# A hybrid decoder layer on 8 cores: five panel slots, four w2 slots, a ring of 8 KB high halves, and half panels of both tiles in turn

### What is the reference?

```python
mods = (silu(c) @ w_ada + b_ada)            # 9 x 1024
(sh1, sc1, gt1, sh2, sc2, gt2, sh3, sc3, gt3) = split(mods, 9)

u = h * (1 + sc1) + sh1
f = (silu(u @ ffn1_w1) * (u @ ffn1_w3)) @ ffn1_w2
h = layer_norm(ALPHA * h + 0.5 * (1 + gt1) * f, ln1_g, ln1_b)

u = h * (1 + sc2) + sh2
z = u @ w_in + b_in                          # 1280 columns: q, k, v, pool input
a = sliding_window_attention(rope(q), rope(k), v, sinks)
m = multiscale_pool(p, w_pool, pool_scale)
y = concatenate([a, m]) @ w_out + b_out
h = layer_norm(ALPHA * h + (1 + gt2) * y, ln2_g, ln2_b)

u = h * (1 + sc3) + sh3
f = (silu(u @ ffn2_w1) * (u @ ffn2_w3)) @ ffn2_w2
h = layer_norm(ALPHA * h + 0.5 * (1 + gt3) * f, ln3_g, ln3_b)
```

### Which lines change?

The buffers are laid out anew: five raw slots in place of six, four w2 slots in place of two, and one ring of six 8 KB high parts (half a panel or one w2 block each) in place of two whole panels and two w2 blocks. The loads get a new order. In the first feed-forward TensorE takes the first half of a panel for both tiles, then the second half for both, and the down products come a block later. In the opening panels 0 and 1 accumulate side by side, two k at a time, as the conditioning sums come; matmuls without use (`stay_busy`) stand in the gaps; ScalarE makes the rounded input that VectorE made. High and low parts are made 4 k at a time. GpSimd issues b_in, w_pool and window earlier. The diff, cut to its core:

```diff
-    order = [("ada", 0), ("ada", 1), ("ada", 2), ("w", 0), ("ada", 3), ("w", 1), ("w2", 0), ("w", 2), ("w2", 1)]
-    for b in BUSY:
-        ahead = [("ada", a) for a in ADA_AHEAD.get(b + 1, ())]
-        order += ahead[:1] + [("w2", b + 1), ("w", b + 2)] + ahead[1:]
-    order += [("ada", ADA_LAST), ("w", ZA), ("w2", BLOCKS - 1), ("w", ZB), ("w", ZC)] + [("ada", a) for a in ADA_MIX]
-    order += [("wo", 0), ("wo", 1)] + [("w", w) for w in range(G0, G0 + 3)] + [("w2", BLOCKS), ("w2", BLOCKS + 1)]
-    order += [("w", G0 + b) for b in range(3, 7)]
+    order = [("ada", 0), ("w", 0), ("ada", 1), ("w", 1), ("ada", 2), ("ada", 3), ("w", 2), ("w2", 0), ("w2", 1), ("w", 3)]
+    for b in range(FIRST + 1, BLOCKS - 1):
+        ahead = [("ada", a) for a in ADA_AHEAD.get(b, ())]
+        order += ahead[:1] + [("w2", b - 1), ("w", b + 1)] + ahead[1:]
+    order += [("w2", BLOCKS - 2), ("ada", ADA_LAST), ("w", ZA), ("w2", BLOCKS - 1), ("w", ZB), ("w", ZC)]
+    order += [("ada", a) for a in ADA_MIX[:2]] + [("wo", 0), ("wo", 1), ("ada", ADA_MIX[2])]
+    order += [("w", G0), ("w", G0 + 1), ("w2", BLOCKS), ("w2", BLOCKS + 1)]
     for b in range(2, BLOCKS):
-        order += [("w2", BLOCKS + b)] + ([("w", G0 + b + 5)] if b + 5 < BLOCKS else [])
+        order += [("w", G0 + b)] + ([("w2", BLOCKS + b)] if b < BLOCKS - 1 else [])
...
-RAW, HIGH = 6, 2
+RAW, HIGH, W2 = 5, 6, 4
...
+OPENING, ROUND = (0, 1, 2, 3, 4, 0, 2), (4, 1, 3, 0, 2)
+SLOT = [OPENING[n] if n < len(OPENING) else ROUND[(n - len(OPENING)) % RAW] for n in range(len(STREAM))]
+BEFORE = [max((m for m in range(n) if SLOT[m] == SLOT[n]), default=None) for n in range(len(STREAM))]
...
-    high = [at(f"high{s}", [P, KC, H], f32r) for s in range(HIGH)]
+    high = [at(f"high{s}", [P, KC // 2, H], f32r) for s in range(HIGH)]
+    high_w2 = [at(f"high_w2{s}", [P, 2, D], f32r, high_at + s * KC * H * 2) for s in range(HIGH)]
...
# SyncE: the wait of a load
-                if n >= RAW:
-                    sp.wait_ge(*used(n - RAW))
+                if BEFORE[n] is not None:
+                    sp.wait_ge(*used(BEFORE[n]))
...
-                if v == BLOCKS:
+                if BLOCKS <= v < BLOCKS + W2:
                     sp.wait_ge(pv_done, 2)
-                elif v >= 2 and v != BLOCKS + 1:
-                    sp.wait_ge(*w2_used(v - 2))
+                elif v >= W2:
+                    sp.wait_ge(*w2_used(v - W2))
...
# GpSimd
+            pool.wait_ge(*w2_used(BLOCKS - 4))
+            rows(b_in[:, :], "b_in", mix_in)
+            pool.dma_start(w_pool[:, :, :], t["w_pool"]).then_inc(mix_in, 16)
+            pool.wait_ge(*w2_used(BLOCKS - 3))
+            pool.dma_start(window[:, :, :, :], t["window"]).then_inc(mix_in, 16)
             power(0)
-
-            pool.wait_ge(*w2_used(BLOCKS - 1))
-            rows(b_in[:, :], "b_in", mix_in)
...
# TensorE: opening and first feed-forward
+            def both(i, half):
+                for tile in (PREV, OWN):
+                    up(2 * i + tile, half * KC // 2, (half + 1) * KC // 2)
...
-            for q in range(EARLY):
-                for tile in range(2):
-                    mm = panel_product(bank(tile), 0, tile, 2 * q, 2 * q + 2, U1, per=1, first=tile == PREV)
+            landed(pe, PLACE["w", 0])
+            stay_busy(5, 3)
+            chunk(0, 0)
+            chunk(0, 1)
+            stay_busy(5, 3)
+            chunk(0, 2)
+            chunk(0, 3)
+            stay_busy(2, 3)
+            for k in range(KC // 2):
+                chunk(1, k)
+            stay_busy(3, UP)
+            for k in range(KC // 2, KC):
+                for i in range(FIRST):
+                    chunk(i, k)
+            both(FIRST, 0)
             gated_transposes(0)
-            for e in range(2, E2):
-                up(e, 0, 4)
-                gated_transposes(e - 1)
...
-                up(e, 4, KC)
-                if e == 2:
-                    down(0)
-                down(e - 1)
+            gated_transposes(1)
+            both(FIRST, 1)
+            gated_transposes(2)
+            gated_transposes(3)
+            for e in range(2 * FIRST):
+                down(e)
+            for i in range(FIRST + 1, BLOCKS - 2):
+                both(i, 0)
+                gated_transposes(2 * i - 2)
+                gated_transposes(2 * i - 1)
+                both(i, 1)
+                down(2 * i - 2)
...
+                down(2 * i - 1)
...
# VectorE: a block of the first feed-forward
-                gate_product(2 * i)
-                low_part(dve, i + 1, 0, 2)
-                for a, g in sums[:n // 4]:
+                for a, g in sums[:n // 3]:
                     ada(a, g, g + 1)
-                gated_low(2 * i)
+                gated_low(2 * i - 2)
+                gated_low(2 * i - 1)
+                low_part(dve, i + 1, 0, 2)
...
+                gate_product(2 * i)
+                low_part(dve, i + 1, 2, 4)
                 gate_product(2 * i + 1)
-                low_part(dve, i + 1, 2, 4)
+                w2_low(i)
...
```

More of the change, by code:

```diff
@@ L42 @@
 E2 = len(GATINGS)
-BUSY = range(1, BLOCKS - 2)
+FIRST = 2
+BUSY = range(FIRST + 1, BLOCKS - 2)
 GROUPS = H // P
@@ L105, with highs, high_slots @@
 PLACE = {what: n for n, what in enumerate(STREAM)}
-QUARTERED = 6
+OPENING, ROUND = (0, 1, 2, 3, 4, 0, 2), (4, 1, 3, 0, 2)
+SLOT = [OPENING[n] if n < len(OPENING) else ROUND[(n - len(OPENING)) % RAW] for n in range(len(STREAM))]
+USE = [SLOT[:n].count(SLOT[n]) for n in range(len(STREAM))]
+BEFORE = [max((m for m in range(n) if SLOT[m] == SLOT[n]), default=None) for n in range(len(STREAM))]
+def highs():
+    items = [("w", b, half) for b in range(FIRST + 1) for half in range(2)] + [("w2", 0), ("w2", 1)]
+    for b in range(FIRST + 1, BLOCKS):
+        items += [("w", b, 0), ("w", b, 1), ("w2", b - 1)]
+    items += [("w2", BLOCKS - 1)] + [("w", z, half) for z in (ZA, ZB) for half in range(2)] + [("w", ZC, 0)]
+    items += [("w", G0, 0), ("w", G0, 1)]
+    for b in range(1, BLOCKS):
+        items += [("w", G0 + b, 0), ("w", G0 + b, 1), ("w2", BLOCKS + b - 1)]
+    return items + [("w2", 2 * BLOCKS - 1)]
+HIGHS = highs()
+LAST_W2 = HIGHS.index(("w2", BLOCKS - 1))
+def high_slots():
+    slots = list(range(HIGH))
+    for n in range(HIGH, len(HIGHS)):
+        if n == LAST_W2:
+            slots.append(slots[HIGHS.index(("w2", BLOCKS - 3))])
+        elif LAST_W2 < n <= LAST_W2 + 2:
+            slots.append(slots[HIGHS.index(("w", BLOCKS - 2, n - LAST_W2 - 1))])
+        else:
+            slots.append(slots[n - HIGH])
+    return slots
+HIGH_SLOT = high_slots()
+HIGH_OF = {what: n for n, what in enumerate(HIGHS)}
+HIGH_BEFORE = [max((m for m in range(n) if HIGH_SLOT[m] == HIGH_SLOT[n]), default=None) for n in range(len(HIGHS))]
 V_BADA, V_G1, V_B1, V_G2, V_B2, V_BOUT, V_PS = 0, 72, 80, 88, 96, 104, 112
@@ L154, in layer @@
     c_one = tmp[0:1, :]
-    g3_row, b3_row = (piece[(len(STREAM) - RAW) % RAW][:, i] for i in range(2))
+    g3_row, b3_row = (piece[SLOT[len(STREAM) - RAW]][:, i] for i in range(2))
     gated = at("gated", [P, 2, 2 * P], f32)
@@ L186, in layer @@
     q_t = at("q_t", [P, PER_KV, P], f32)
-    k_t = at("k_t", [P, 2, P], f32)
[L188 to L195, removed]
+    probs = at("probs", [P, 2, PER_KV, P], f32)
+    diff_t = at("diff_t", [P, 4, P], f32)
+    assert cur[0] == over + 3 * 2 * D * 4
+    b_in = at("b_in", [P, IN_W], f32)
+    w_pool = at("w_pool", [P, 4, P], f32)
+    k_t = at("k_t", [P, 2, P], f32)
+    assert cur[0] == end <= nc.sbuf_usable_end, (cur[0], nc.sbuf_usable_end)
     ident = tables[:, T_ID:T_ID + P]
@@ L253, in panel_used, with high_used @@
             return up_done, E2 + w - G0 + 1
+        def high_used(n):
+            what = HIGHS[n]
+            if what[0] == "w2":
+                return w2_used(what[1])
+            w, half = what[1:]
+            if half == 0 and not BLOCKS <= w < G0:
+                return half_done, (w if w < BLOCKS else w - G0 + BLOCKS) + 1
+            return panel_used(w)
         def down_through(e):
@@ L267, in used, with landed, high_slot, high_span @@
             return {"w": panel_used(x), "wo": (part_done, PARTS_BEFORE[2] + 1 + 2 * x), "ada": (ada_sum, GROUPS * (x + 1))}[kind]
[L269 to L274, removed]
+        def landed(eng, n):
+            eng.wait_ge(raw_in[SLOT[n]], 16 * (USE[n] + 1))
+        def high_slot(w, k):
+            if w == ZC:
+                return high_zc[HIGH_SLOT[HIGH_OF["w", w, 0]]][:, k]
+            return high[HIGH_SLOT[HIGH_OF["w", w, k // 4]]][:, k % 4]
+        def high_span(w, q, qn):
+            if w == ZC:
+                return high_zc[HIGH_SLOT[HIGH_OF["w", w, 0]]][:, 2 * q:2 * qn]
+            return high[HIGH_SLOT[HIGH_OF["w", w, q // 2]]][:, 2 * (q % 2):2 * (q % 2) + 2 * (qn - q)]
+        def high_w2_of(v):
+            return high_w2[HIGH_SLOT[HIGH_OF["w2", v]]]
+        def spans(q0, q1):
```

(210 more changed lines are left out.)

173 lines of the change are left out of this document (85 added, 88 removed).

### What does the profiler show before the change?

How to read it: one execution, slowest core, us unless ns; L and a number is a source line. 1 busy time by engine, 2 the same in 40 slices (tenths; PEclk the granted TensorE clock), 3 DMA queues, 4 the chain that set the end, 5 groups by cost and what they waited for, 6 DMA issues and landing times.

```text
span 422.4 us, 4345 instructions; the slowest of 8 cores (412.8 to 422.4 us)
## 1 busy us (share of the span) xinstructions
PE 359.2 (85%) x1556; PEld 278.9 (66%) x1556; DVE 323.4 (77%) x508; ACT 206.2 (49%) x328; POOL 6.6 (2%) x16
## 2 busy tenths in 40 slices
PE   3304879999997799999999897999969999999991
PEld 1303658888885678777877776783648887678860
DVE  2477855587985687779984996978698878789966
ACT  2004345434442454344442465348859767676740
POOL 0000000000000000000000010000000000010000
PEclk9999989999999699999999999999999999999997
DMA  6999997999999799999999997697799999987321
GB/s 154 356 272 255 364 311 280 305 291 319 302 304 346 254 318 323 350 334 358 286 323 364 309 304 251 248 307 242 225 331 337 360 329 322 348 258 278 111 88 50
DMA packets 16503, 121.10 MB, mean 287 GB/s; under 512 B 1697, under 2 KB 2721, under 8 KB 9058
## 3 DMA queue, kind: packets, MB, share of 16 engines
q1 hardware_dynamic: 15794, 118.33, 85.4%
q0 software_dynamic: 688, 2.49, 1.6%
HBM read 120.29 MB, written 0.52 MB: 286 GB/s over the span
## 4 chain that ended last, share of the span: by engine, by line
PE 48%; DMA 21%; issue 13%; SPq 7%; DVE 7%; ACT 3%; POOL 1%; POOLq 0%; DVEq 0%; ACTq 0%
DMA raw<-up 10%; DMA w_raw<-down 9%; PE ps L382 8%; PE ps L384 8%; PE ps L383 8%; SPq L312 6%; PE ps L421 5%; PE ps L423 5%; PE ps L422 5%; DMA w_pool<-w_pool 3%; PE ps L526 3%; DVE low L285 2%; DVE w_lo L834 1%; PE ps L408 1%; PE ps L534 1%
## 5 line engine op out<-in xcount | busy, mean ns | idle before, releaser
L382 PE MATMUL ps<-high,u_hi 128*128 128x512 f32 (+1 forms) x304 | 123.4, 406 | 20.5 <-DVE low L285 18.2
L285 DVE TENSOR_TENSOR low<-raw,high 128x1024 fp32r<-128x1024 f32 (+1 forms) x100 | 115.6, 1198 | 10.9 <-ACT high L623 10.8
L384 PE MATMUL ps<-high,u_lo 128*128 128x512 f32 (+1 forms) x304 | 118.6, 390 | 0.0
L383 PE MATMUL ps<-low,u_hi 128*128 128x512 f32 (+1 forms) x304 | 118.5, 390 | 0.0
L623 ACT ACTIVATE high<-raw 128x1024 fp32r<-128x1024 f32 (+1 forms) x100 | 98.1, 1033 | 11.8 <-DMA raw<-up 11.8
L856 DVE SCALAR_TENSOR_TENSOR piece<-piece,c_row 128x1024 f32<-128x1024 f32 x72 | 85.7, 1221 | 17.6 <-DMA piece<-ada 17.4
L382 PEld LDWEIGHTS ps<-high,u_hi 128*128 128x128 f32 x304 | 58.3, 192 | 34.7 <-DVE low L285 18.6
L630 ACT ACTIVATE w_hi<-w_raw 128x1024 fp32r<-128x1024 f32 x44 | 44.2, 1054 | 55.1 <-DMA w_raw<-down 55.1
L834 DVE TENSOR_TENSOR w_lo<-w_raw,w_hi 128x1024 fp32r<-128x1024 f32 x44 | 51.8, 1220 | 23.5 <-ACT w_hi L630 23.5
L384 PEld LDWEIGHTS ps<-high,u_lo 128*128 128x128 f32 x304 | 58.1, 191 | 12.6
L383 PEld LDWEIGHTS ps<-low,u_hi 128*128 128x128 f32 x304 | 58.3, 192 | 11.3 <-issue 0.5
(11 more groups left out here) (109 smaller groups left out, 211.5 us busy)
## 6 DMA issues: line engine op xcount, KB each, us to landing
raw<-up SPq DMA_DIRECT2D x20, 2048.0 KB, 15.5
piece<-ada SPq DMA_DIRECT2D x14, 2048.0 KB, 19.6
w_raw<-down SPq DMA_DIRECT2D x22, 1024.0 KB, 8.7
piece<-ada SPq DMA_DIRECT2D x16, 512.0 KB, 17.5
raw<-up SPq DMA_DIRECT2D x8, 512.0 KB, 21.7
raw<-w_in SPq DMA_DIRECT2D x2, 2048.0 KB, 18.9
raw<-w_out SPq DMA_DIRECT2D x2, 2048.0 KB, 13.0
h<-x_rows SPq DMA_DIRECT2D x2, 512.0 KB, 10.6
```

The lines of the kernel that those rows point to most:

```text
L285: eng.tensor_tensor(low[s][:, k, 0:n], raw[s][:, k, 0:n], high[w % HIGH][:, k, 0:n].bitcast(f32), ALU.subtract).then_inc(low_ok, 1)
L382: pe.matmul(out, x_h, high[hs][:, k, 0:n], start=(k == 0), stop=False)
L383: pe.matmul(out, x_h, low[ls][:, k, 0:n], start=False, stop=False)
L384: mm = pe.matmul(out, x_l, high[hs][:, k, 0:n], start=False, stop=(k == last))
```

### How fast was the old version?

| what | value |
|---|---|
| time, median of 3 runs | 427.5 us (426.23 to 428.43) |
| profiled execution, span of the slowest core | 422.4 us (cores 412.8 to 422.4) |
| busy: PE, DVE, ACT | 359.2 us (85%), 323.4 us (77%), 206.2 us (49%) |
| moved by DMA | 121.10 MB, mean 287 GB/s |
| share of the 16 DMA engines, large loads | 85.4% |
| chain that ended last | PE 48%, DMA 21%, issue 13%, SP queue 7%, DVE 7%, ACT 3% |

### Did it help?

The edit cost 4.0% of the run time.

The changed kernel took 445.3 us (median of 4 runs, 440.5 to 452.6) against 426.9 us for the kernel before: a ratio of 1.040 (95% interval 1.033 to 1.047), so 17 us slower by the ratio and 18 us by the medians. Core 1 took 429.7 us, against 419.7 us before.

A forecast was written before the change was run, and what follows sets the result against it. DMA was taken to bound the opening, then TensorE and DMA, both close to full, to about 250 us. 427.5 - 4 (opening) - 4.5 (first feed-forward) - 3 (mixing) - 1 (second feed-forward) = 415 us, between 403 and 427.

The forecast's parts named there:

- The opening gains 4 us: Opening: panels 0 and 1, built side by side, both end near 63 us instead of 67, so 4 us gained.
- the stall at 120-140 us another 4.5: First feed-forward: 120-140 us ran 22 matmuls fewer, 4.9 us, behind w2 loads; 4.5 us counted as gained.
- Four w2 slots and later down products cover the w2 wait in the first feed-forward: First feed-forward: four w2 slots and down products a block later cover the wait for w2 loads, gaining 4.5 us.
- the cap that the forecast had named: First feed-forward: a DMA share already at 0.96 limits what can be caught up, so 4.5 us counted, not 4.9.
- The second feed-forward gains 1 us: Second feed-forward: w2 gets deeper buffers, but the third panel's load waits for an output product; 1 us gained.
- The long conversions: In the 22 blocks: longer one-instruction conversions delay small gating steps; with fewer panels landed, 0.6 us a block; slower 0.14.
- its way to a slower kernel: Fewer panels landed in the second feed-forward and delayed gating steps, 0.6 us in each of 22 blocks: 430 us; slower 0.14.
- Five panel slots starve the second feed-forward: Second feed-forward starts with fewer panels landed; with delayed gating steps, 0.6 us in each of 22 blocks; slower 0.14.
- Mixing gains 3 us by the earlier w_pool load: Mixing: 250-270 us lost 13 matmuls, 2.9 us, with 12.16 us of w_pool load in the chain; earlier loads gain 3 us.

### Why was the prediction wrong?

415 us was forecast, 12 us faster; the measured time is 17 to 18 us slower. The main cause is a pair, each shown by a run: against a mended order the new order of loads cost about 11 us, and the long conversions (2,048 elements in one instruction) cost about 11 us. With only the order mended (three loads of the first feed-forward issued earlier, and in the second the panels issued ahead of w2 blocks that wait longer) the changed kernel took 433.0 us, with only the conversions cut back to 1,024 elements 434.2 us, and with both 422.6 us, against 430.7 us for the kernel before beside it. The mended order is not that of the kernel before, so these are losses against what the new buffers allow. With both mends the change is a gain of 7 to 8 us, on few runs and without an interval.

Below, a gating is the step between the up and the down product of a block and tile: 33 in all, 0 to 21 in the first feed-forward and 22 to 32 in the second, each timed by the start of its transposes. Times before and changed are medians over the same four cores (0, 1, 4 and 5).

- *The opening gains 4 us, the stall at 120-140 us another 4.5.* Right in the main: the changed kernel reaches gating 11, with as many matmuls issued, 7 us earlier (144.5 against 151.4 us), and 120-140 us holds 91 matmuls in place of 68. But the parts fell otherwise. After 96 matmuls, panels 0 and 1, it was 5 us ahead (60.2 against 65.3), as forecast; at gating 3 only 1 us (76.6 against 77.7), because panel 2 then waited for its long conversions: with short ones gating 3 started at 73.2. The stall gave back 5.5 us.
- *Four w2 slots and later down products cover the w2 wait in the first feed-forward.* This step failed: it held up to gating 11, and after that the wait came back larger. It took a free slot for a load in flight. SyncE issues in program order and waits in place, so a w2 load with a free slot stood behind a panel that waited for its own: nothing was issued from 166 to 187 us, then 8 MB within 3.2 us, and the last w2 block landed 28.6 us after its issue. From gating 11 to 21 the changed kernel took 99.0 us, the kernel before 87.6. Three loads issued ahead of the panels that they stood behind brought gatings 11 to 17 from 56.3 to 50.0 us; the rest of that stage then waited for a panel while the DMA was busy for 0.97 to 1.00, near the cap that the forecast had named. With short conversions besides, on another chip, that wait was shorter; why is open.
- *The second feed-forward gains 1 us.* This is the term that missed most: from gating 22 to the last matmul it went from 91.5 to 103.6 us, 12 us more. About half is again the order: SyncE waited 25.9 us for a w2 slot while the next panel's slot came free 12 us before the end of that wait, and the DMA was busy for 0.71. With the panels issued first the DMA share was 0.99 and the stage took 98.1 us; short conversions alone brought it to 100.6 us. The rest is not assigned.
- *The long conversions.* They were in the forecast only as part of its way to a slower kernel (430 us, with a chance of 0.14 for slower), as a hold-up of small gating steps at 0.6 us a block, a price that it took from no row. They cost 11 us, and the clearest line is at the panels: one instruction of 2,048 elements on each of ScalarE and VectorE puts 4.36 us between ScalarE's start and the first matmul, two of 1,024 put 2.36. The Trainium skill, "VectorE: DVE Perf Modes", section "The TRN2 errata", says that one large tile pays a fixed cost once where small ones pay it each time. The trace agrees on busy time (2.29 us for one against 2 x 1.22), and shows that it is the wrong thing to save where the next engine waits for the first half.
- *Five panel slots starve the second feed-forward*, the other part of that way to a slower kernel. Not shown as a cause: the kernel before with five slots took 431.2 us beside 430.7. A few us in that stage can't be excluded.
- *Mixing gains 3 us by the earlier w_pool load.* The wait for w_pool is gone on every core, but from gating 21 to 22 the stage went from 77.5 to 81.0 us; with both mends, on the other chip, it was 79.3. The wait was not what set that stage's length: 12.16 us of the chain on core 6 were a load of which VectorE waited for only 2.5 us, and there the stage, at 76.6 us, was the shortest of the eight cores (the row of the wait on core 6: total us, times, longest).

```profile
DVE z_prev L1030 <- DMA w_pool<-w_pool: 2.5, 1, 2.5
```

- *The clock* was left out of the sum. After a wait the matmuls ran at 0.43 us in place of 0.23, 1.2 in place of 2.4 GHz. After gating 11 TensorE idled 30 us (before: 12) and spent 32 us at the lower clock (before: 9), so each stall cost more than its own length. The Trainium skill, "TensorE: Matmul & The Clock Gate", section "HAM oscillation — how this bites in real kernels", describes waits for DMA that drop the clock; the trace agrees.

Open: the share of panels, w2 blocks, ScalarE and VectorE in the conversions' 11 us wasn't tried apart, nor were the half panels, the later down products and the new opening; and the runs with both mends were made on another chip than those with one.

### What carries over to other kernels?

In a queue that issues in order, more slots help only loads that stand at its head: sort the queue by when slots come free, and read the queue's own timeline for stretches without an issue while the DMA share falls. Where one engine feeds the next, the length of an instruction is latency: halving it cost 3 to 5% more busy time here and won 11 us. A stall of TensorE is to be priced with the matmuls at the lower clock after it (0.43 us each here in place of 0.23).

### What did the runs show of the hardware?

The conversions' busy time hardly depends on the cut: 110.1 us for the panels' low parts in long instructions, 113.2 us in short ones, while the kernel's time moved by 11 us. Nor does a DMA share of 1.00 mean one rate: core 1 of the kernel before moved 324 GB/s at 160-180 us (share 1.01) and 350 GB/s at 220-240 us (share 1.00).
